# Expert gathers of 2 experts by 64 tokens in place of 4 experts by 32 tokens, in an encoder step with product-key expert retrieval

## The edit

A gather now fetches 2 experts for each of 64 tokens; a block is still four gathers and 4 experts of 128 tokens, in two pairs. `xs` holds each token twice in place of four times, so it takes 2 x 1024 elements of a partition in place of 4 x 1024, and what is freed is a tenth slot. `wst` has 64 columns for each gather and one buffer in place of two. The v rows are added by matmuls of 64 output rows in two column groups, and each pair's slots go back after its four matmuls. The waits and the walk's model are adapted.

```diff
@@ -68,7 +68,7 @@
 IDX_RING = 4
 ROUTES = TILES * PH
 C_GMIX, C_BGATE, C_BDW, C_GCLN, C_BCLN, C_GSUB, C_GQ, C_M, C_NM, C_EPS = 0, 8, 24, 32, 40, 48, 49, 51, 52, 53
-C_I32, C_DW = 54, 86
+C_I64, C_DW = 54, 118
 COLS = C_DW + DT * TAPS
 R_LAM, R_IOTA, R_GFFN = 0, 4 * DH, 4 * DH + TOPK
 ROWS = R_GFFN
@@ -188,7 +188,7 @@
         if self.i >= min(GATHERS, TOPK * self.route) or self.now < self.landed[self.i]:
             return False
         tile, q = divmod(self.i, PER_TILE)
-        return tile == 0 or q >= 4 or self.now >= self.done_at[self.i - 4] + TOKENS_US
+        return tile == 0 or q >= 2 or self.now >= self.done_at[self.i - 2] + TOKENS_US
 
     def go_on(self):
         pieces = 0
@@ -380,7 +380,7 @@
 
 
 ITEMS = GATHERS + TILES
-FIRST_SLOTS = 9
+FIRST_SLOTS = 10
 
 
 def slot_plan():
@@ -425,9 +425,9 @@
     u_r = sb("u", DT * U_T)
     kT_r, v_r = sb("kT", 4096), sb("v", 4096)
     w_r = sb("w", W_RING * 2048)
-    uv_r, xs4 = sb("uv", FIRST_SLOTS * 2048), sb("xs4", 4 * D)
+    uv_r, xs2 = sb("uv", FIRST_SLOTS * 2048), sb("xs2", 2 * D)
     res_r, idx_r = sb("res", IDX_RING * 16), sb("idx", IDX_RING * 16)
-    wst_r = sb("wst", 2 * 128)
+    wst_r = sb("wst", 256)
     work, srch = sb("work", 3072), sb("srch", 1200)
     sq_r, rz_r = sb("sq", 2 * 512), sb("rz", 2 * 512)
     psum = ctx.enter_context(nc.psum_tensor("psum", [P, 8, 512], F32))
@@ -455,12 +455,12 @@
     uv = [r[:, s * 2048:(s + 1) * 2048] for r, n in ((uv_r, FIRST_SLOTS), (v_r, 2), (kT_r, 2), (w_r, W_RING)) for s in range(n)]
     ck = [w_r[:, s * 2048:s * 2048 + 1024].rearrange("p (h t) -> p h t", h=HEADS) for s in range(W_RING)]
     cv = [w_r[:, s * 2048 + 1024:(s + 1) * 2048].rearrange("p (h e) -> p h e", h=HEADS) for s in range(W_RING)]
-    xs = xs4[:, :].rearrange("p (j n) -> p j n", j=4)
+    xs = xs2[:, :].rearrange("p (j n) -> p j n", j=2)
     sq = [sq_r[:, s * 512:(s + 1) * 512] for s in range(2)]
     rz = [rz_r[:, s * 512:(s + 1) * 512] for s in range(2)]
-    res = [res_r[:, 16 * n:16 * n + 16].rearrange("p (j c) -> p j c", j=4) for n in range(IDX_RING)]
+    res = [res_r[:, 16 * n:16 * n + 16].rearrange("p (j c) -> p j c", j=2) for n in range(IDX_RING)]
     idx = [idx_r[:, 16 * n:16 * n + 16].bitcast(U32) for n in range(IDX_RING)]
-    wst = [wst_r[:, s * 128:(s + 1) * 128].rearrange("p (j t) -> p j t", j=4) for s in range(2)]
+    wst = wst_r[:, :].rearrange("p (e t) -> p e t", e=4)
 
 
     probs = [work[:, s * 1024:(s + 1) * 1024].rearrange("p (m k) -> p m k", m=2) for s in range(2)]
@@ -507,11 +507,11 @@
     s_o = psum[:, 7, 256:320]
     p_lg = lambda u: psum[:, 2 + u % 3, :]
     p_T, p_o = psum[:, 5, :], psum[:, 7, 256:512]
-    spread_ps = psum[:, 7, 0:32].rearrange("p (j k c) -> p j k c", j=4, k=2)
+    spread_ps = psum[:, 7, 0:32].rearrange("p (j k c) -> p j k c", j=2, k=2)
 
     keys_in, gffn_in, head_ready = sem("keys_in"), sem("gffn_in"), sem("head_ready")
     consts_in, hist_in, xT_in, x_in = [sem(n) for n in ("consts_in", "hist_in", "xT_in", "x_in")]
-    xs_in = [sem(f"xs_in{j}") for j in range(4)]
+    xs_in = [sem(f"xs_in{j}") for j in range(2)]
     sc_stored, sc_landed = [[sem(f"{n}{s}") for s in range(2)] for n in ("sc_stored", "sc_landed")]
     w_landed = [sem(f"w_landed{s}") for s in range(W_RING)]
     uv_landed = [sem(f"uv_landed{s}") for s in range(SLOTS)]
@@ -588,7 +588,7 @@
                 if q == H_AT:
                     pool.wait_ge(y_stored, 16 * (tile + 1))
                 else:
-                    pool.wait_ge(v_used, (PER_TILE * tile + q - (q > H_AT)) // 4 + 1)
+                    pool.wait_ge(v_used, (PER_TILE * tile + q - (q > H_AT)) // 2 + 1)
             elif SLOT[m] >= FIRST_SLOTS + 4:
                 pool.wait_ge(blk_ps, GROUPS * BLOCKS)
             elif SLOT[m] >= FIRST_SLOTS + 2:
@@ -601,7 +601,7 @@
         for i in range(GATHERS):
             tile, q = divmod(i, PER_TILE)
             h, c = divmod(q, TOPK)
-            kq, j = divmod(c, 4)
+            kq, j = divmod(c, 2)
             if q == H_AT:
                 m = h_item(tile)
                 free(m)
@@ -613,7 +613,7 @@
                 pool.wait_ge(idx_ready, k + 1)
             free(m)
             nc.gpsimd.indirect_dma_start(out=uv[SLOT[m]], out_offset=None, in_=exp_uv,
-                                         in_offset=bass.IndirectOffsetOnAxis(ap=idx[k % IDX_RING][:, 4 * j + kq:4 * j + kq + 1], axis=0)
+                                         in_offset=bass.IndirectOffsetOnAxis(ap=idx[k % IDX_RING][:, 8 * j + kq:8 * j + kq + 1], axis=0)
                                          ).then_inc(uv_landed[SLOT[m]], 16)
         pool.wait_ge(k_stored, 32)
         pool.wait_ge(v_stored, 48)
@@ -898,10 +898,10 @@
             spread_read()
             output_read()
             in_7["spreads"] += 1
-            by_rank = ig[n % 4].rearrange("p (k c a) -> p a k c", k=2, c=4)
-            for j in range(4):
-                for a in range(4):
-                    last = nc.tensor.matmul(spread_ps[32 * a:32 * a + 32, j, :, :], ident[:, 32 * j:32 * j + 32], by_rank[:, a, :, :],
+            by_rank = ig[n % 4].rearrange("p (k c a) -> p a k c", k=2, c=8)
+            for j in range(2):
+                for a in range(2):
+                    last = nc.tensor.matmul(spread_ps[64 * a:64 * a + 64, j, :, :], ident[:, 64 * j:64 * j + 64], by_rank[:, a, :, :],
                                             start=True, stop=True)
             last.then_inc(sp_ps, 1)
 
@@ -912,11 +912,14 @@
             pe.wait_ge(diag_ready, k + 1)
             if k % 32 == 0 and k > 0:
                 pe.wait_ge(y_done, k // 32)
-            for s in range(2):
-                for j in range(4):
-                    last = nc.tensor.matmul(psum[32 * j:32 * j + 32, s, :], wst[k % 2][:, j, :], uv[SLOT[item_of(4 * k + j)]][:, D + s * 512:D + (s + 1) * 512],
-                                            start=(k % 32 == 0), stop=(k % 32 == 31))
-            last.then_inc(v_used, 1)
+            for pair in range(2):
+                first, end = (k % 32 == 0 and pair == 0), (k % 32 == 31 and pair == 1)
+                for s in range(2):
+                    for j in range(2):
+                        e = 2 * pair + j
+                        last = nc.tensor.matmul(psum[64 * j:64 * j + 64, s, :], wst[:, e, :], uv[SLOT[item_of(4 * k + e)]][:, D + s * 512:D + (s + 1) * 512],
+                                                start=first, stop=end)
+                last.then_inc(v_used, 1)
 
         @front.part
         def conv(g, j, part):
@@ -1216,12 +1219,12 @@
         def reload(pieces):
 
             while loaded[0] < pieces:
-                tile, j = divmod(loaded[0], 4)
+                tile, j = divmod(loaded[0], 2)
                 act.wait_ge(hx_stored[tile], 32)
                 if tile >= 1:
-                    act.wait_ge(dots, PER_TILE * (tile - 1) + H_AT + j + 1)
-                for a in range(4):
-                    act.dma_start(xs[32 * a:32 * a + 32, j, :], hx[tile * P + 32 * j:tile * P + 32 * j + 32, D:2 * D]).then_inc(xs_in[j], 16)
+                    act.wait_ge(dots, PER_TILE * tile - 2 + j + 1)
+                for a in range(2):
+                    act.dma_start(xs[64 * a:64 * a + 64, j, :], hx[tile * P + 64 * j:tile * P + 64 * j + 64, D:2 * D]).then_inc(xs_in[j], 16)
                 loaded[0] += 1
 
         def gather(i):
@@ -1233,10 +1236,10 @@
                 if k >= 2:
                     act.wait_ge(diag_ready, k - 1)
                 nc.scalar.activation(a_act[k % 2], a_dot[k % 2], ACT.Gelu_apprx_tanh).then_inc(acted, 1)
-            if q > H_AT and tile + 1 < stored[0]:
-                reload(4 * (tile + 1) + q - H_AT)
+            if q == PER_TILE - 1 and tile + 1 < stored[0]:
+                reload(2 * (tile + 1) + 1)
             if q == 0 and tile < TILES:
-                reload(4 * (tile + 1))
+                reload(2 * (tile + 1))
             if (q == 7 and tile >= 1) or i == GATHERS + 1:
                 act.wait_ge(y_done, tile)
                 act.dma_start(y_s if tile == 1 else y_p[(tile - 2) * P:(tile - 1) * P, :], uv[SLOT[h_item(tile - 1)]][:, 0:D]).then_inc(y_stored, 16)
@@ -1550,24 +1553,26 @@
             elif piece == 5:
                 dve.wait_ge(sp_ps, n + 1)
                 nc.vector.tensor_copy(res[n % IDX_RING], spread_ps[:, :, 1, :]).then_inc(sp_done, 1)
-                nc.vector.tensor_copy(idx[n % IDX_RING].rearrange("p (j c) -> p j c", j=4), spread_ps[:, :, 0, :]).then_inc(idx_ready, 1)
+                nc.vector.tensor_copy(idx[n % IDX_RING].rearrange("p (j c) -> p j c", j=2), spread_ps[:, :, 0, :]).then_inc(idx_ready, 1)
 
         def weights(k):
             n = k // 4
             dve.wait_ge(acted, k + 1)
             dve.wait_ge(sp_done, n + 1)
-            did(nc.vector.tensor_tensor(w4, a_act[k % 2], res[n % IDX_RING][:, :, k % 4], ALU.mult))
+            c = 2 * (k % 4)
+            by_gather = lambda a: a.rearrange("p (c j) -> p c j", c=2)
```

(21 more changed lines are left out.)

## The computation

```python
def peer(xn, w_pq, sub_keys, expert_u, expert_v):
    ...
    def one(xt):                      # 128 tokens at a time
        q = (xt @ w_pq).reshape(PEER_BLOCK, PEER_HEADS, 2, D_KEY_HALF)
        s = jnp.einsum('thpd,hpkd->thpk', q, sub_keys).astype(jnp.float32)
        ts, ti = lax.top_k(s, PEER_TOPK)
        ...
        best_s, best_j = lax.top_k(cand_s, PEER_TOPK)
        idx = jnp.take_along_axis(cand_i, best_j, axis=-1)
        g = jax.nn.softmax(best_s, axis=-1)
        u = expert_u[idx]
        act = jax.nn.gelu(jnp.einsum('thkd,td->thk', u, xt).astype(jnp.float32))
        w = (g * act).astype(xt.dtype)
        return jnp.einsum('thk,thkd->td', w, expert_v[idx])
    ...

def layer_forward(...):
    xn = rms_norm(x, g_mix)
    q, k, v, c, gt = jnp.split(xn @ w_in, SPLITS, axis=-1)
    ...                               # attention, convolution branch, gates
    h = x + (ga * attn_out + gc * conv_out) @ w_out
    y = h + peer(rms_norm(h, g_ffn), w_pq, sub_keys, expert_u, expert_v)
    return y, k, v, conv_state
```

## Where the time went without the edit

| What | Value |
|---|---|
| Median of 3 runs | 2608.37 us (2603.71 to 2609.9) |
| Profiled execution, its own time | 2611.04 us, span 2608.6 us |
| TensorE matmuls | 1781.6 us busy (68%), 10772 instructions |
| VectorE | 1458.6 us busy (56%) |
| ScalarE, GpSimd | 686.6 us (26%), 718.6 us (28%) |
| Moved by DMA | 882.75 MB, mean 338 GB/s; gathers' queue 673.75 MB |
| Loads of `xs` | 80 of 128 KB, 13.7 us each from issue to landing |
| DMA share of 0 to 325, 325 to 650, 650 to 975 us | 0.65, 0.80, 0.78 |
| DMA share of 1300 to 1625, 1625 to 1950, 1950 to 2275 us | 0.88, 1.02 (410 GB/s), 1.01 (413 GB/s) |
| GpSimd waiting for the expert matmuls' end, 325 to 1300 us | 633.7 us in 47 waits |
| Chain that ended last | PE 46%, DMA 36%, issue 7%, VectorE 5% |
| Gathers issued by 975 us, by 1300 us | 137, 209 (of 640) |

### Its profile

One profiled execution on the slowest core, in us unless ns is written; L12 is line 12 of the kernel. 1 busy time (PEld: TensorE's weight loads), 2 busy tenths in 40 slices (PEclk: granted clock), 3 DMA queues, 4 the chain that ended last, 5 costly groups with the idle time before them and its releaser, 6 DMA issues.

```text
span 2608.6 us, 29977 instructions
## 1 busy us (share of the span) xinstructions
PE 1781.6 (68%) x10772; PEld 1219.8 (47%) x10772; DVE 1458.6 (56%) x4013; ACT 686.6 (26%) x1584; POOL 718.6 (28%) x649
## 2 busy tenths in 40 slices
PE   8999769989799788996777777785323333233333
PEld 8889647766477575774554555553000000000000
DVE  1551154477643225546767645556756777577764
ACT  2551122466432112335653311111100110001000
POOL 0000112222222002222223322334434444344441
PEclk9989879999899899998988888897556666666665
DMA  8537879975689668996657999999999999999996
GB/s 283 200 114 252 309 273 395 362 293 210 267 339 395 273 239 317 406 363 263 236 218 296 405 369 420 421 421 421 421 364 421 421 421 420 373 420 421 421 420 252
DMA packets 134851, 882.75 MB, mean 338 GB/s; under 512 B 16688, under 2 KB 23216, under 8 KB 32304
## 3 DMA queue, kind: packets, MB, share of 16 engines
q0 software_dynamic: 92880, 673.75, 64.4%
q1 hardware_dynamic: 24448, 171.37, 17.4%
q10 hardware_dynamic: 17376, 35.72, 4.0%
HBM read 860.80 MB, written 19.98 MB: 338 GB/s over the span
## 4 chain that ended last, share of the span: by engine, by line
PE 46%; DMA 36%; issue 7%; DVE 5%; POOL 3%; ACT 2%; ACTq 1%; SPq 0%; DVEq 0%; POOLq 0%
PE psum L641 20%; DMA uv<-in_exp_uv,idx 16%; DMA kT<-in_exp_uv,idx 10%; PE psum L937 8%; PE psum L917 8%; DMA v<-in_exp_uv,idx 5%; PE psum L655 3%; DMA w<-in_exp_uv,idx 2%; POOL uv L615 2%; DMA xs<-hx 1%; PE psum L777 1%; PE psum L795 1%; DVE uv L1586 1%; POOL v L615 1%; PE psum L692 1%
## 5 line engine op out<-in xcount | busy, mean ns | idle before, releaser
L615 POOL DMA_INDIRECT uv<-in_exp_uv,idx x474 | 522.2, 1102 | 1609.4 <-PE psum L917 1073.3
L1586 DVE CUSTOM_DVE_ANT_0 uv<-uv,xs 128x1024 f32<-128x1024 f32 x474 | 575.6, 1222 | 452.4 <-DMA uv<-in_exp_uv,idx 402.9
L917 PE MATMUL psum<-uv,wst 128*32 128x512 f32 x1896 | 444.7, 801 | 375.8 <-DVE wst L1563 344.7
L641 PE MATMUL psum<-xn,w 128*128 128x256 f32 (+1 forms) x3072 | 587.7, 351 | 7.9 <-DVE xn L1297 5.1
L641 PEld LDWEIGHTS psum<-xn,w 128*128 128x128 f32 x3072 | 512.8, 195 | 89.7 <-issue 33.7
L917 PEld LDWEIGHTS psum<-uv,wst 128*32 128x32 f32 x1896 | 78.2, 132 | 570.4 <-DVE wst L1563 405.5
L1235 ACT ACTIVATE small<-small 128x4 f32<-128x4 f32 x160 | 32.9, 205 | 981.8 <-DVE small L1586 981.0
L917 PE MATMUL psum<-v,wst 128*32 128x512 f32 x220 | 127.1, 947 | 76.2 <-DVE wst L1563 76.2
L917 PE MATMUL psum<-kT,wst 128*32 128x512 f32 x224 | 118.2, 939 | 70.5 <-DVE wst L1563 53.2
L917 PE MATMUL psum<-w,wst 128*32 128x512 f32 x220 | 103.0, 1040 | 79.7 <-DVE wst L1563 79.7
L960 ACT ACT_TABLE_LOAD x114 | 146.3, 1283 | 3.9 <-issue 1.8
(11 more groups left out here) (178 smaller groups left out, 2414.5 us busy)
## 6 DMA issues: line engine op xcount, KB each, us to landing
w<-in_wts SPq DMA_DIRECT2D x144, 1024.0 KB, 8.8
xs<-hx ACTq DMA_DIRECT2D x80, 128.0 KB, 13.7
w<-in_caches SPq DMA_DIRECT2D x8, 1024.0 KB, 4.9
uv<-in_exp_uv,idx POOLq DMA_INDIRECT x474, 19.0
srch<-scs ACTq DMA_DIRECT2D x40, 128.0 KB
scs<-work ACTq DMA_DIRECT2D x16, 256.0 KB, 7.5
u<-in_keys SPq DMA_DIRECT2D x3, 1024.0 KB, 5.8
hx<-y ACTq DMA_DIRECT2D x5, 512.0 KB, 6.8
```

The lines of the kernel that those rows point to most:

```text
L615: nc.gpsimd.indirect_dma_start(out=uv[SLOT[m]], out_offset=None, in_=exp_uv, in_offset=bass.IndirectOffsetOnAxis(ap=idx[k % IDX_RING][:, 4 ...
L641: last = nc.tensor.matmul(bank(n)[:, part * T:(part + 1) * T], wslot[position(n) % W_RING][:, k, part * P:(part + 1) * P], rows_of[:, k, : ...
L917: last = nc.tensor.matmul(psum[32 * j:32 * j + 32, s, :], wst[k % 2][:, j, :], uv[SLOT[item_of(4 * k + j)]][:, D + s * 512:D + (s + 1) * 512],
L1586: nc.vector.tensor_tensor_reduce(row, row, xs[:, j, :], 1.0, 0.0, ALU.mult, ALU.add, a_dot[k % 2][:, j:j + 1]).then_inc(dots, 1)
```

## Timing with the edit

The edit cost 2.4% of the run time.

The changed kernel takes 2671.36 us (median of 4 runs, 2665.7 to 2676.9), beside 2608.1 us of the kernel before: a ratio of 1.0245, 95% interval [1.0219, 1.0271]. It is 63 us slower. The prediction had 2632 us.

A forecast was written before the change was run, and what follows sets the result against it. TensorE was taken to bound the kernel until about 1300 us and saturated DMA from 1625 us. The terms +72 -12 -37 gave about +23 us, so 2632 us, 0.9% slower, with a range of 2575 to 2690 us.

The forecast's parts named there:

- The matmuls' time doubles: Expert matmuls with 64 output rows: a block takes eight steps for four; 99 us added before 1300 us, +72 us counted.
- Half the loads of `xs`: DMA loads of xs: 40 in place of 80 of 128 KB, 5 MB less, about -12 us.
- The tenth slot brings 10 to 20 of the 209 gathers up to 1300 us forward: GpSimd's gathers up to 1300 us: issued earlier, 25 to 50 us off the saturated tail, -37 us in the sum.
- The strongest way to a faster kernel: TensorE's added time falls into idle time, 30 gathers move forward: about 2560 us; chance of any faster result 0.31.

## Looking back

### Why the prediction had the direction right and the size wrong

The main cause of the loss is TensorE time in the dense part. The expert matmuls, which add the v rows, write 64 output rows in two column groups in place of 32 in four, so a block of them (4 experts of 128 tokens) takes 3.65 us in place of 1.92 us at a granted clock of 1.00, and until the dense part ends its work waits behind them on the same engine. With four column groups put back and all else as changed (a kernel that leaves half of the tokens out of the sum, with the same transfers), the time fell from 2671 to 2588 us; with matmuls added to that which nobody waits for, of about the same length as the added steps (3.57 us for a block with them, 3.59 us for a block of the changed kernel) and behind the return of the slots, it rose again to 2668 us. So it is TensorE's time that costs, not a later return of slots.

Step by step, the prediction had three terms, +72 -12 -37 us:

- **The matmuls' time doubles, and 65 to 80 us of it count, nearly all ahead of 1300 us: right in kind, and 4 us low at most.** Putting two column groups for four cost 76 us in the order of work that the kernel before has and 84 us in the changed one. In the order of before, 83 blocks stand ahead of the dense part's end; the trace has 179 us of expert matmuls there with four column groups and 320 us with two, 142 us more. The dense part ended 78 us later (1778 to 1856 us). Of the rest, 54 us went into time in which TensorE had waited (248 to 194 us from 310 us on), and its other work took 10 us less. The split between early and late came out too: one and the same dense matmul stood at 1260 us with four groups and at 1327 us with two, so 67 of the 82 us added ahead of it counted, and 11 of the 59 us behind it. Behind the dense part's end nothing more was lost, since DMA was saturated: both kernels moved 414 to 415 GB/s between 1950 and 2275 us. The doubling itself is in the two traces: four steps of 0.85 us in a block with four column groups, eight starts with two, and 1.92 against 3.65 us at a granted clock of 1.00, 1.9 times.
- **Half the loads of `xs`, about -12 us: right in kind, and at most a little small.** With the four column groups and the old order put back, all that stays of the change (gathers of 64 tokens, half the bytes of `xs`, a real tenth slot, one buffer of `wst`, fewer matmuls for spreading a route) gave 2591 us, ratio 0.9924 [0.9894, 0.9953], or 19 us less than the 2610 us that the kernel before took beside it, with 8 us of uncertainty. An estimate from the traces: 5.4 MB less at 421 GB/s is 13 us of it. No run had the smaller loads alone, so this share is not shown, nor what the rest is, if it is anything.
- **The tenth slot brings 10 to 20 of the 209 gathers up to 1300 us forward, worth 25 to 50 us (-37 in the sum): this is the step that failed.** The order with ten slots was worth nothing: -3 us with four column groups, +4 us with two. With four column groups GpSimd had issued 207 gathers by 1300 us in the order of ten slots, and 205 in the order of nine; the kernel before had issued 204 (the 209 count GpSimd's five other instructions too). So 2 moved forward in time, not 10 to 20. The tenth slot itself is in all the kernels tried, so its own worth cannot be told from the rest of the 19 us above; with it and the old order, 205 gathers in place of 204 were out by 1300 us.

  Two parts of the step were off. The prediction scaled by the number of slots, 11% more, where the walk, which places gathers by its own model of times, jumps: 128 of the first tile's gathers stand ahead of the end of the second group's attention in place of 81, and 389 of 640 ahead of the dense part's end in place of 334. And a gather placed earlier among the dense work was not a gather saved. The first tile has 128 gathers, and the next tile's routes come only when the second group's dense part is nearly through; the gathers' queue ran dry and waited 242 us for them where it had waited 83 us. The wait for slots that the term counted on did shrink, from 648 to 477 us between 325 and 1300 us with four column groups, but the wait for routes grew from 83 to 239 us. DMA's idle time between 325 and 1625 us was 243 us in one order and 242 us in the other. The other side of the same sum: with four column groups the dense part ended 143 us later for the 55 gathers, 2.6 us for each, and one gather in the tail takes (2591 - 1778) / 306 = 2.7 us.

By these runs the three terms are about +80, -19 and 0, or +61 us. That they add up to nearly the measured 63 us is no further evidence, since each run differs from the next by one of the terms. Two of the facts that break the third term stood in the trace of before: GpSimd already waited 82.6 us for the second tile's routes, so a quicker supply of slots would lengthen that wait unless the routes came sooner too; and the DMA share at the end of the dense part was already 1.02, so that nothing was to be had there.

The strongest way to a faster kernel, in the prediction, was that TensorE's added time falls into its idle time and the tenth slot carries 30 gathers forward. 55 went forward among the dense work and gained nothing, and about half of the added time (78 of 142 us) was on the path.

### What to carry to other kernels

Where transfers set the end, ask of every gain in buffers whether the transfer engines are idle less in sum, from the first one to the last: here the order for ten slots issued the first tile's gathers sooner (94 by 650 us in place of 74, with four column groups), and DMA's idle time between 325 and 1625 us was 242 us in place of 243; it had only moved behind them. Find in the trace the longest wait for new work (here: GpSimd for the next routes, not for slots) before a value is put on a slot. And where dense work waits its turn on the same engine, price a form of matmul by the time it holds the engine: here two column groups in place of four took a block from 1.92 to 3.65 us. Filling matmuls that nobody waits for show in one run how much of it counts: here 80 us.

### What the runs showed of the hardware

The granted clock in the saturated stretch from 1950 to 2275 us was higher in the kernels with more work on TensorE, but not in step with its busy time. The rows of that stretch (PE, PEld, DVE, ACT, POOL busy, clock, DMA share, GB/s) for four column groups with the order of nine slots, for two column groups with that order, and for four groups with the filling matmuls:

```profile
1950.00:2275.00 325.00, 113.64 (x556) 21.51 (x552) 229.34 (x614) 30.09 (x63) 144.44 (x125) 0.55 1.01 415
```

```profile
1950.00:2275.00 325.00, 182.95 (x560) 52.04 (x560) 228.66 (x606) 29.20 (x63) 142.27 (x125) 0.70 1.01 414
```

```profile
1950.00:2275.00 325.00, 188.14 (x1384) 77.59 (x1387) 229.51 (x643) 37.12 (x75) 144.11 (x121) 0.81 0.99 402
```

It was 0.55 at 114 us of busy TensorE, 0.70 at 183 us and 0.81 at 188 us. Of the stretch's 650 windows of half a microsecond, the clock reads 0.50 in 578, 362 and 227 and 1.00 in 54, 232 and 373, in the order of the rows, so the second and third kernels had more of the stretch at 1.00. But the kernel before had 0.66 at 115 us of busy TensorE, and the changed kernel 0.73 at 209 us, so busy time alone does not order the five (the changed kernel and the one with the filling matmuls still had dense work until 2002 and 2001 us). In the first two the clock made no difference to what was moved: DMA was saturated at 415 and 414 GB/s.

In the saturated stretches DMA moved up to 421 GB/s in a slice of the page, with the gathers of 64 tokens by 2 experts (the changed kernel) as with those of 32 tokens by 4 (the kernel before).
